# Output and down projections of a hybrid decoder layer, and its last two norms, turned feature-major

### What is the reference?

```python
def rms_norm(x, g):
    xf = x.astype(jnp.float32)
    y = xf * lax.rsqrt(jnp.mean(xf * xf, axis=-1, keepdims=True) + EPS)
    return (y * g.astype(jnp.float32)).astype(x.dtype)

def hybrid_layer(x, ...):
    xn = rms_norm(x, norm_mix)
    proj = xn @ w_in                       # 1024 -> 2048
    b_g, c_g, xc, u = jnp.split(proj, [W_CONV, 2 * W_CONV, 3 * W_CONV], axis=-1)
    conv_out, conv_new = short_conv_group(b_g, c_g, xc, conv_past, conv_w)
    ssm_out, hr, hi = s5_group(u, ...)     # ends with z * sigmoid(z @ w_glu + b_glu)
    x = x + jnp.concatenate([conv_out, ssm_out], axis=-1) @ w_out   # 1024 -> 1024
    hn = rms_norm(x, norm_ffn)
    x = x + (jax.nn.silu(hn @ w_gate) * (hn @ w_up)) @ w_down       # 1024 -> 2816 -> 1024
    return x, conv_new, hr, hi
# after the one layer: y = rms_norm(x, norm_final)
```

### What was edited?

The output projection now takes 128 columns of w_out as weights and a chunk of up to 436 positions as the moving side; the sum with x is feature-major (X2T), with x given to the kernel in that layout (`xt`) and y left in it. The columns that TensorE streams for the two projections are as many as before. A norm's sum over channels runs across partitions now: ScalarE squares each block into float32, four matmuls with a 128x32 matrix of ones, one for each quarter of the chunk and each in its own group of 32 columns of the array, add up eight blocks in PSUM bank 6; ScalarE and VectorE make the inverse root of the 128 x 109 result; four float32 matmuls with a 128x128 selection matrix spread it over all partitions into bank 7, from where VectorE multiplies it into the block and its channel's weight. Only six banks are left in the ring of the projections. For the final norm VectorE adds up the eight squares of a chunk first, so that one group of four matmuls is enough; only the last chunk, of 128 positions, sums them on TensorE. The transposes behind the GLU go, and x1 and y move in larger transfers.

```diff
+DCH = CH5[:4] + [(CH5[4][0], 2048), (2048, NPOS)]
...
+        X2T = [T("X2T%d" % i, o, [128, 8 * 436]) for i, o in enumerate((87040, 69632, 103424, 162560))]
+        SQT = [T("SQT%d" % i, 137984 + i * 1760, [128, 436]) for i in range(4)]
...
+        ONE = mt("ONE", [128, 32])
...
+        X1R = [T("X1R%d" % i, o, [128, 8 * 436]) for i, o in enumerate((0, 13952, 176640))]
+        TM1 = T("TM1", 190592, [128, 436])
+        YT = T("YT", 27904, [128, 8, 128])
+        TQ = [T("TQ%d" % i, 32000 + 512 * i, [128, 128]) for i in range(5)]
+        ACC, TMP = PARP[:, 0:436], [PARP[:, 448:884], TM1[:, :]]
+        RSN = [XC[i][:, 0:109] for i in range(2)]
+        SEL = H0[:, :, :, :].rearrange("p r a b -> p (r a b)").rearrange("p (j m) -> p j m", j=4)
...
+            wix = cycle((4, 5, 0, 1, 2, 3))
...
-            def w_out(t):
-                e.wait_ge(*GTV((last_q(t), 3)))
-                for half in range(2):
-                    b = next(eight)
-                    for w in BK.turn(b, ("wo", t, half), X1V, (t, half)):
+            def w_out(q, dm):
+                lo, hi = CH5[q]
+                if dm == 0:
+                    e.wait_ge(*GTV((q, 3)))
+                b = next(wix)
+                for w in BK.turn(b, ("wo", q, dm), X1V, (q, dm)):
+                    e.wait_ge(*w)
+                for k in range(8):
+                    mm = e.matmul(PSUM[:, b, 0:hi - lo], lhsT=WOUT[k][:, dm * 128:(dm + 1) * 128],
+                                  rhs=MIX[k][:, lo:hi], start=(k == 0), stop=(k == 7))
+                mm.then_inc(WO.sem, WO.up((q, dm)))
+
+            def sums(ci, q, dm, src, ready, first, last):
+                nb = sel_n(ci, q) // 4
+                e.wait_ge(*ready)
+                if first:
+                    for w in BK.turn(6, ("sm", ci, q), RT, (ci, q)):
                         e.wait_ge(*w)
-                    for k in range(8):
-                        mm = e.matmul(PSUM[:, b, :], lhsT=MIX[k][:, t * 128:(t + 1) * 128],
-                                      rhs=WOUT[k][:, half * 512:(half + 1) * 512], start=(k == 0), stop=(k == 7))
-                    mm.then_inc(WO.sem, WO.up((t, half)))
-
-            def gate_up(f, q):
+                for j in range(4):
+                    mm = e.matmul(PSUM[32 * j:32 * j + 32, 6, 0:nb], lhsT=ONE[:, :], rhs=src[:, j * nb:(j + 1) * nb],
+                                  start=first, stop=last, tile_position=(0, 32 * j), skip_group_check=True)
+                mm.then_inc(SM.sem, SM.up((ci, q, dm)))
+
+            def sums1(q, dm):
+                sums(1, q, dm, SQT[(8 * q + dm) % 4], SQ((1, q, dm)), dm == 0, dm == 7)
+
+            def sums2(d, dm):
+                sums(2, d, dm, TQ[dm % 5], SQ((2, d, dm)), dm == 0, dm == 7)
+
+            def roots(ci, q, b, sig_, by):
+                nb = sel_n(ci, q) // 4
+                e.wait_ge(*RCP((ci, q)))
+                for w in BK.turn(b, ("rb", ci, q), sig_, by):
+                    e.wait_ge(*w)
+                for j in range(4):
+                    mm = e.matmul(PSUM[:, b, j * nb:(j + 1) * nb], lhsT=SEL[:, j, :], rhs=RSN[q % 2][:, 0:nb],
+                                  start=True, stop=True)
+                mm.then_inc(RB.sem, RB.up((ci, q)))
+
+            def gate_up(f, q, gi, ring):
                 lo, hi = CH5[q]
                 if q == 0:
                     e.wait_ge(*LDGU[f % 3](f))
                 if f == 0:
-                    xt_ready(1, q)
-                for gi, by in ((0, SLA), (1, ACV)):
-                    b = next(eight)
-                    for w in BK.turn(b, ("gu", f, q, gi), by, (f, q)):
-                        e.wait_ge(*w)
-                    for k in range(8):
-                        mm = e.matmul(PSUM[:, b, 0:hi - lo], lhsT=WGU[f % 3][:, gi, k, :], rhs=XT[:, k, lo:hi],
-                                      start=(k == 0), stop=(k == 7))
-                    mm.then_inc(GU.sem, GU.up((f, q, gi)))
-
-            def down(t):
-                if t == 0:
+                    e.wait_ge(*XNV((1, q, 7)))
+                b = next(ring)
+                for w in BK.turn(b, ("gu", f, q, gi), (SLA, ACV)[gi], (f, q)):
+                    e.wait_ge(*w)
+                for k in range(8):
+                    mm = e.matmul(PSUM[:, b, 0:hi - lo], lhsT=WGU[f % 3][:, gi, k, :], rhs=XT[:, k, lo:hi],
+                                  start=(k == 0), stop=(k == 7))
+                mm.then_inc(GU.sem, GU.up((f, q, gi)))
+
+            def down(d, dm):
+                lo, hi = DCH[d]
+                if (d, dm) == (0, 0):
                     e.wait_ge(*LDWD(NF - 1))
-                if t == 0:
                     e.wait_ge(*ACV((NF - 1, 4)))
-                for half in range(2):
-                    b = next(eight)
-                    for w in BK.turn(b, ("dn", t, half), Y1V, (t, half)):
-                        e.wait_ge(*w)
-                    for f in range(NF):
-                        mm = e.matmul(PSUM[:, b, :], lhsT=ACT_[f][:, t * 128:(t + 1) * 128],
-                                      rhs=WD[f][:, half * 512:(half + 1) * 512], start=(f == 0), stop=(f == NF - 1))
-                    mm.then_inc(DN.sem, DN.up((t, half)))
+                b = next(wix)
+                for w in BK.turn(b, ("dn", d, dm), Y1V, (d, dm)):
+                    e.wait_ge(*w)
+                for f in range(NF):
+                    mm = e.matmul(PSUM[:, b, 0:hi - lo], lhsT=WD[f][:, dm * 128:(dm + 1) * 128],
+                                  rhs=ACT_[f][:, lo:hi], start=(f == 0), stop=(f == NF - 1))
+                mm.then_inc(DN.sem, DN.up((d, dm)))
 
...
-            e.wait_ge(*LDWO(6))
-            for t in range(NTILE):
-                w_out(t)
-                if t >= 3:
-                    tr(1, t - 3)
-            tr(1, 14)
-            gate_up(0, 0)
-            tr(1, 15)
-            gate_up(0, 1)
-            tr(1, 16)
-            for q in range(2, 5):
-                gate_up(0, q)
-            for f in range(1, NF):
-                for q in range(5):
-                    gate_up(f, q)
-            for t in range(NTILE - 1):
-                down(t)
-            t = NTILE - 1
-            for i, (lo, hi) in enumerate(TAIL):
-                b = next(eight)
-                for w in BK.turn(b, ("dn", t, i), Y1V, (t, i)):
-                    e.wait_ge(*w)
-                for f in range(NF):
-                    mm = e.matmul(PSUM[:, b, 0:hi - lo], lhsT=ACT_[f][:, t * 128:(t + 1) * 128],
-                                  rhs=WD[f][:, lo:hi], start=(f == 0), stop=(f == NF - 1))
-                mm.then_inc(DN.sem, DN.up((t, i)))
+            e.wait_ge(*LDWO(7))
+            e.wait_ge(*PP("sel"))
+            for q in range(5):
+                for dm in range(8):
+                    w_out(q, dm)
+                    if dm >= 2:
+                        sums1(q, dm - 2)
+                    elif q:
+                        sums1(q - 1, 6 + dm)
+                    if q and dm == 3:
+                        roots(1, q - 1, 7, XNV, (1, q - 1, 7))
+            sums1(4, 6)
+            gate_up(0, 0, 0, wix)
+            sums1(4, 7)
+            gate_up(0, 0, 1, wix)
+            gate_up(0, 1, 0, wix)
+            roots(1, 4, 7, XNV, (1, 4, 7))
+            gate_up(0, 1, 1, wix)
+            for f, q in gu_order[2:]:
+                for gi in range(2):
+                    gate_up(f, q, gi, wix if f < 2 else eight)
+            for d in range(5):
+                for dm in range(8):
+                    down(d, dm)
+                    if d and dm == 0:
+                        sums(2, d - 1, 0, ACC, AQV((d - 1, 7)), True, True)
+                    if d and dm == 1:
+                        roots(2, d - 1, 7, YOV, (d - 1, 7))
+            for dm in range(8):
+                down(5, dm)
+                if dm == 0:
+                    sums(2, 4, 0, ACC, AQV((4, 7)), True, True)
+                if dm == 2:
+                    roots(2, 4, 7, YOV, (4, 7))
+                if dm == 3:
+                    sums2(5, 0)
+                    sums2(5, 1)
+                if dm > 3:
+                    sums2(5, dm - 2)
+            sums2(5, 6)
+            sums2(5, 7)
+            roots(2, 5, next(wix), YOV, (5, 1))
...
+            def sq1(q, dm):
+                n = 8 * q + dm
+                e.wait_ge(*X1V((q, dm)))
+                if n >= 4:
+                    e.wait_ge(*SM((1, (n - 4) // 8, (n - 4) % 8)))
+                e.activation(out=SQT[n % 4][:, 0:sel_n(1, q)], in_=x2k(q, dm), func=AF.Square).then_inc(
+                    SQ.sem, SQ.up((1, q, dm)))
+
+            def root(ci, q, dm):
+                nb = sel_n(ci, q) // 4
+                e.wait_ge(*SM((ci, q, dm)))
+                if q >= 2:
+                    e.wait_ge(*RB((ci, q - 2)))
+                e.activation(out=RSN[q % 2][:, 0:nb], in_=PSUM[:, 6, 0:nb], func=AF.Sqrt, scale=1.0 / D,
+                             bias=PARA[:, A_EPS:A_EPS + 1]).then_inc(RT.sem, RT.up((ci, q)))
+
```

(239 more changed lines are left out.)

195 lines of the change are left out of this document (54 added, 141 removed).

### Where does the old version spend its time?

One profiled execution on the slowest core, in us unless ns is written; L12 is line 12 of the kernel. 1 busy time (PEld: TensorE's weight loads), 2 busy tenths in 40 slices (PEclk: granted clock), 3 DMA queues, 4 the chain that ended last, 5 costly groups with the idle time before them and its releaser, 6 DMA issues.

```text
span 778.2 us, 12582 instructions; the slowest of 8 cores (772.4 to 778.2 us)
## 1 busy us (share of the span) xinstructions
PE 728.5 (94%) x4411; PEld 383.1 (49%) x4434; DVE 343.2 (44%) x526; ACT 264.2 (34%) x553; POOL 87.8 (11%) x148
## 2 busy tenths in 40 slices
PE   1679999998699999999999999999999999999997
PEld 0445655554345555555555555555555444444444
DVE  4999879897258882122121221212212122333233
ACT  6689697551354451111111111111111121111112
POOL 2032265431000010010010010010000000000000
PEclk9999999999899999999999999999999999999999
DMA  8926485558758854243233233233220233333321
GB/s 255 285 66 133 97 181 83 101 94 161 182 218 269 257 176 87 41 68 55 42 64 60 41 58 64 42 53 70 41 41 0 109 108 109 109 109 108 109 84 79
DMA packets 41517, 83.82 MB, mean 108 GB/s; under 512 B 3952, under 2 KB 20336, under 8 KB 41456
## 3 DMA queue, kind: packets, MB, share of 16 engines
q1 hardware_dynamic: 30656, 58.49, 24.0%
q0 software_dynamic: 10368, 24.12, 19.4%
q10 hardware_dynamic: 432, 0.41, 0.2%
HBM read 84.10 MB, written 23.02 MB: 138 GB/s over the span
## 4 chain that ended last, share of the span: by engine, by line
PE 87%; DVE 5%; issue 3%; ACT 2%; DMA 2%; POOL 0%; DVEq 0%; ACTq 0%; SPq 0%; POOLq 0%
PE PSUM L470 42%; PE PSUM L484 19%; PE PSUM L312 11%; PE PSUM L455 8%; PE PSUM L292 2%; PE PSUM L444 1%; PE PSUM L618 1%; ACT CT L693 1%; DMA z_s<-UG 1%; DVE TB L1060 1%; DVE XN L1026 1%; DMA PART<-parb 1%; PE PSUM L413 1%; PE PSUM L355 1%; PE PSUM L407 1%
## 5 line engine op out<-in xcount | busy, mean ns | idle before, releaser
L470 PE MATMUL PSUM<-XT,WGU 128*128 128x436 bf16 (+1 forms) x1760 | 324.0, 347 | 0.0
L470 PEld LDWEIGHTS PSUM<-XT,WGU 128*128 128x128 bf16 x1760 | 171.9, 98 | 151.0
L1162 DVE TENSOR_TENSOR ACT<-PSUM,SIL 128x436 bf16<-128x436 f32 (+1 forms) x110 | 67.2, 611 | 252.6 <-PE PSUM L470 252.3
L484 PE MATMUL PSUM<-WD,ACT 128*128 128x512 bf16 x689 | 151.2, 379 | 2.0 <-DVE ACT L1162 1.3
L949 ACT ACTIVATE SIL<-PSUM 128x436 f32<-128x436 f32 (+1 forms) x110 | 58.6, 533 | 259.0 <-PE PSUM L470 258.9
L312 PE MATMUL PSUM<-XT,WIN 128*128 128x436 bf16 (+1 forms) x640 | 125.6, 353 | 2.7 <-DVE VX L1085 2.5
L484 PEld LDWEIGHTS PSUM<-WD,ACT 128*128 128x128 bf16 x704 | 68.8, 98 | 84.3 <-issue 1.4
L312 PEld LDWEIGHTS PSUM<-XT,WIN 128*128 128x128 bf16 x640 | 61.3, 99 | 57.3 <-issue 7.0
L455 PE MATMUL PSUM<-WOUT,MIX 128*128 128x512 bf16 x264 | 60.8, 381 | 0.5
L624 ACT ACTIVATE JNK<-X1R 128x1024 bf16<-128x1024 f32 x16 | 16.9, 1057 | 130.2 <-DVE X1R L1403 130.2
L1403 DVE TENSOR_TENSOR X1R<-PSUM,X1R 128x512 f32<-128x512 f32 x32 | 22.1, 691 | 79.5 <-PE PSUM L484 79.5
(11 more groups left out here) (164 smaller groups left out, 506.0 us busy)
## 6 DMA issues: line engine op xcount, KB each, us to landing
WGU<-wgu POOLq DMA_DIRECT2D x22, 512.0 KB, 5.2
XR<-x SPq DMA_DIRECT2D x17, 512.0 KB, 13.0
X<-x SPq DMA_DIRECT2D x17, 512.0 KB, 6.6
x_s<-X SPq DMA_DIRECT2D x17, 512.0 KB, 3.9
X1R<-x_s SPq DMA_DIRECT2D x17, 512.0 KB, 4.2
y<-YO SPq DMA_DIRECT2D x16, 512.0 KB, 2.9
WD<-wd POOLq DMA_DIRECT2D x22, 256.0 KB, 5.9
WIN<-win POOLq DMA_DIRECT2D x16, 256.0 KB, 6.1
```

Of the source, the lines that this page charges most:

```text
L470: mm = e.matmul(PSUM[:, b, 0:hi - lo], lhsT=WGU[f % 3][:, gi, k, :], rhs=XT[:, k, lo:hi], start=(k == 0), stop=(k == 7))
L484: mm = e.matmul(PSUM[:, b, :], lhsT=ACT_[f][:, t * 128:(t + 1) * 128], rhs=WD[f][:, half * 512:(half + 1) * 512], start=(f == 0), stop=(f ...
L1162: e.tensor_tensor(out=ACT_[f][:, lo:hi], in0=PSUM[:, b, 0:hi - lo], in1=SIL[(5 * f + q) % 2][:, 0:hi - lo], op=MUL).then_inc(ACV.sem, ACV. ...
```

### How fast was the old version?

| | |
|---|---|
| time, median of 3 runs | 778.86 us (777.93 to 778.92) |
| profiled execution, span of the slowest core | 778.2 us (cores 772.4 to 778.2) |
| TensorE matmul busy | 728.5 us, 94% |
| TensorE weight load busy (beside the matmuls) | 383.1 us, 49% |
| VectorE / ScalarE / GpSimd busy | 343.2 / 264.2 / 87.8 us |
| chain that ended last | PE 87%, DVE 5%, issue 3%, ACT 2%, DMA 2% |

### What was expected?

TensorE's stream was taken to bound the kernel. 778.9 - 8 (transposes) + 9 (sums) + 7.5 (spreading) + 3.5 (waits) + 3 (last chunk) gave about 794; predicted 793 us as waits may partly vanish, range 784 to 801.

### What happened to the run time?

Change in run time: +3.8%.

The kernel after takes 808.26 us (median of 4 runs, 808.03 to 808.69) beside 778.89 us before: a ratio of 1.0378, interval 1.0362 to 1.0393. It is 29.4 us slower, twice the 14 us that were forecast, and outside the range of 784 to 801 us.

A forecast was written before the change was run, and what follows sets the result against it.

The forecast's parts named there:

- What bounds the kernel: From the output projection on, TensorE's stream bounds: it hardly idles, 0.4 us before the output projection's matmuls in 76 us.
- The sums of the second norm: Float32 matmuls in groups of 32 columns, in TensorE's program order: 160 sums cost 7.5 us.
- The rate of the columns: Float32 in 32-column groups, four side by side: 64 matmuls of 128 columns in 3.5 us, 55 ns each; 47 ns for 109.
- The spreads: Selection matmuls on all 128 array columns, not side by side: four times 47 ns each, 0.75 us a chunk, 7.5 us for ten.
- The last norm: Sums of the final norm cost some 1.5 us; its spreads are counted at 0.75 us a chunk.
- The transposes: 136 transposes removed: 10.2 us busy, partly overlapping neighbours, 7.3 us at the streaming rate; taken as 8 us saved.
- The waits for bank 7: TensorE waits behind the fourth block for VectorE to free bank 7: about 1.2 us in three chunks, 3.5 us.
- The narrow last chunk: The last chunk's 176 matmuls of 128 columns change weights each time, 72 ns against 54: 3 us more.
- The end: The stretch behind the last matmul was left as it is, with no time added.

### Why the direction was right and the size half of what it was

The change makes the kernel slower because the float32 matmuls that sum the squares and spread the inverse roots sit in TensorE's stream, which bounds the kernel. With these matmuls and the roots behind them left out, the kernel took 774.19 us, below the 778.9 us of before; with them it took 808.26 us. That is 34.1 us of cost against 4.6 us of gain. The cost is twice what was forecast above all because each of 40 visits to groups of 32 columns of the array costs about 0.24 us beside its columns.

The sum, term by term, from the traces of the kernel before, of the kernel after and of the one without sums and spreads (spans 778.2, 806.8 and 773.2 us):

| term | forecast us | measured us | from |
|---|---|---|---|
| transposes gone, output projection turned | -8 | -5.6 | 390.1 us before, 384.6 us without sums, from the first output projection to the last gate and up matmul |
| second norm: sums, spreads, waits | 7.5 + 3.75 + 3.5 | 23.6 | the same stretch after, 408.1 us |
| last chunk of 128 positions | 3 | 0.9 | down projection 161.5 us before, 162.4 us without sums |
| last norm: sums and spreads | 1.5 + 3.75 | 8.8 | the same after, 171.2 us |
| behind the last matmul | 0 | 2.4 | 5.5 us before, 7.9 us after |
| starts of the two stretches | 0 | -1.4 | 219.86 and 218.63 us, gaps of 1.25 and 1.04 us |
| together | 15 | 28.6 | 806.8 - 778.2 |

- **What bounds the kernel: right.** The prediction said that TensorE hardly idles from the output projection on, so that every matmul added there is paid in full. The two stretches that hold the added matmuls grew by 23.6 and 8.8 us, nearly all of the 34.1 us.
- **The sums of the second norm: the step that failed.** They were sized at 7.5 us, 0.19 us for a group of four matmuls side by side in groups of 32 columns, on the ground that a row of float32 matmuls early in the kernel before showed 55 ns each. A group costs 0.40 us, and 40 of them about 16 us. 0.24 us of it is a fixed price for leaving the whole array for the column groups and coming back, paid 40 times, about 10 us, and it was in no term of the sum. Three runs show it. With four groups put together the cost of four fell from 1.60 to 0.88 us and the time to 802.52 us. With squares and ones in bf16 a group still cost 0.25 us, 803.43 us in all. With the same bf16 quarters sent through the whole array, which uses four times the array's time, a group cost 0.18 us, nothing but its columns; the kernel, which then takes its roots from the first quarter's sums alone, took 799.2 and 800.2 us. A quarter of the 0.18 us is the columns' share of four bf16 quarters side by side, so some 0.20 of the 0.25 us are fixed. The Trainium skill, page "TensorEngine Tiling (Array Packing)", section "Key Properties", says that changing the tiling mode, and not only the tile, drains TensorE; the 0.24 us agree with it, though no run here takes the drain apart from the first weight load that can't be hidden behind it.
- **The rate of the columns: right, by luck.** The prediction took the row's 64 records for 64 matmuls in 3.5 us. They are 32 matmuls, since each float32 matmul leaves two records, but the same 3.5 us hold 32 more matmuls of a second row, which take turns with them. So 64 matmuls of 128 columns did take 3.52 us, 55 ns each: the two slips cancel. For 109 columns that is 0.19 us a group, and a further group in one visit measured 0.16 us. The row could not show the fixed price: its matmuls in column groups follow one another with none through the whole array between them.
- **The spreads: right in kind, too small.** Forecast at 0.75 us a chunk from columns alone, they took 0.87 to 0.98 us. In bf16 a spread took 0.20 us and the kernel 800.1 us, so float32 is the price. The columns did not set it: a spread of 76 columns took 0.91 us, as long as those of 109 in the down projection (0.87 to 0.93 us). That the weight loads set it is argued, not shown by a run of its own. The trace shows 192 ns (median) for a 128x128 float32 weight load and 98 ns for a bf16 one, and eight records in 0.98 us are 0.12 us each. The Trainium skill, page "TensorE: Matmul & The Clock Gate", section "Weight-path perf modes — Fast Weight Load (FWL) and DoubleRow", has the fast weight load on for 128 weights of any type but float32; the two durations agree.
- **The last norm: too small.** Of its 8.8 us, against 5.25 us forecast, five spreads are 4.5 us and a wait for VectorE 0.9 us; that leaves 3.4 us for nine visits for sums, forecast at 1.5 us.
- **The transposes: too large.** 8 us were put down; with the transposes gone, the output projection turned and no sums or spreads in it, the stretch from the output projection to the last gate and up matmul was 5.6 us shorter. No run takes the transposes out alone.
- **The waits for bank 7: right.** 1.2 us were forecast in three chunks, 1.1 us were seen. With the spreading one block later they were gone and the kernel took 805.45 us, 2.8 us less.
- **The narrow last chunk: too large.** Its matmuls took 11.0 us for 176, 63 ns each (10.0 us, 57 ns each, with the sums and spreads left out), and not the 72 ns of a row of short bursts of transposes.
- **The end: left out and wrong.** Behind the last matmul come a square, a sum, a root, an inverse and a spread, each on another engine than the step before it, and 2.4 us more than before. The last spread alone took 1.49 us, for 32 columns. The granted clock was 1.00 up to 801 us and 0.50, the 1.2 GHz level, from 802 to 803 us, after TensorE had been busy for 0.26 and 0.20 us in the two microseconds from 799 to 801 us.

### What carries over to other kernels?

A reduction over partitions put on a bound TensorE is paid in visits, not only in columns: sum elsewhere or collect several blocks for one visit, and for small matmuls between large ones prefer the whole array to column groups; here bf16 quarters one after another cost 0.18 us and side by side 0.25 us. Keep float32 out of 128-wide weights where bf16 will do (0.20 against 0.98 us a spread). And before a row's busy time is divided by its count, count in the code how many instructions the row should have, and look whether another row ran in the same time.

### What did the runs show that was not expected?

- Going from bf16 matmuls on the whole array to matmuls in groups of 32 columns and back cost about 0.24 us each time with float32 in the groups, and some 0.20 us with bf16.
- Inside a visit the column groups do run side by side: a further group of four float32 matmuls of 109 columns cost 0.16 us, less than the 0.18 us that four bf16 ones take through the whole array one by one. The Trainium skill, page "FP8 and Floating Point Precision", section "TensorE Precision Notes", gives four passes for true float32; an estimate by that rule is 4 x 109 columns at 2.4 GHz, 0.18 us for four groups side by side, which agrees to 0.02 us.
- A layout that needs no transposes behind the GLU was worth 4.6 us (774.19 against 778.83 us) when nothing was asked in return, less than the 8 us put down for the transposes.
